# Second tile's input and forget products moved into the first tile's output stage

### What does this kernel compute?

```python
mod = silu(c) @ w_ada + b_ada                       # (B, 6*1024): shift, scale, gate for two sub-layers
u = rmsnorm(h, norm_mix_w) * (1 + sc_a) + sh_a
q, f, v, g, p = split(u @ w_in)                     # 5 x 512 columns
# group A: gated linear recurrence, 4 heads, state 128x128, chunks of 32
forget = lb + (1 - lb) * sigmoid(f); k = 1 - forget; b = cumsum(log(forget)) inside a chunk
scores = (silu(q) * exp(b - b_ref)) . (k * exp(b_ref - b)), causal
S = exp(b_last) * S + (k * exp(b_last - b))^T v     # from chunk to chunk
o = rmsnorm(scores v + (silu(q) * exp(b)) S) * silu(g)
# group B: trailing means over 2, 4, 8, 16 tokens minus the token, a 128x128 map per group
h = h + gt_a * (concat(o, pooled) @ w_out)
u = rmsnorm(h, norm_mlp_w) * (1 + sc_m) + sh_m
h = h + gt_m * (square(relu(u @ w_up)) @ w_down)    # width 4096
return rmsnorm(h)
```

### What was edited?

In tile 0's output stage the state products of block j+1 (`chain(0, j + 1)`) stand ahead of block j's output product. Behind the first half of the output projection stand tile 1's transposes (`n1_tr`), behind the second half its four forget products (`f_mm`); ScalarE and VectorE get tile 1's norm, evacuation, tanh and forget in the matching places. Since `ucT` is still in use there, tile 1's modulated input lies in rows 16 to 23 of `hidT`. The homes of the `w_ada` blocks move accordingly, block 7 is loaded behind the four `w_out` pieces instead of ahead of them, and up pieces 0 to 3 instead of 0 and 1 are kept in `hidT` outside the ring. Two of tile 1's `w_in` pieces are loaded earlier, and up pieces 2, 3 and 12, 13 swap the tile in which they are stored to the scratch.

```diff
-        first_plain = {... "wup": 0 if 2 <= pc < 12 else 1, ...}[kind]
+        first_plain = {... "wup": 0 if 4 <= pc < 14 else 1, ...}[kind]
...
-    for i, p in enumerate(ring):
-        p.slot = 8 + i if i < 2 else (i - 2) % 8
+    early = use[0][:2] + use[0][8:10]
+    for i, p in enumerate(early):
+        p.slot = 8 + i
+    for i, p in enumerate([p for p in ring if p not in early]):
+        p.slot = i % 8
...
-            return (wsl[i], 0) if i < 8 else (hidT, (24 + 4 * (i - 8)) * TT)
+            return (wsl[i], 0) if i < 8 else (hidT, (24, 28, 8, 12)[i - 8] * TT)
...
         def ada_home(hb):
-            return (u2T, 0) if hb % 4 == 3 else (hidT, hb % 4 * 8 * TT)
+            return (u2T, 0) if hb in (3, 6) else (hidT, (0, 8, 16, 0, 0, 8, 0, 0, 8, 24)[hb] * TT)
+
+        def urow(t, k, off=0, n=TT):
+            return V(hidT, (16 + k) * TT + off, [[1, n]]) if t == 1 else V(ucT, k * TT + off, [[1, n]])
+
+        def tr1_bank(t, kp):
+            return (4, 5, 7, 4)[kp] if t == 1 else 4 + kp
...
 # TensorE, tile 0
             for j in range(4):
-                chain(0, j)
-                if j == 0: ...
-                else:
-                    mean_mm(0, j - 1)
                 if j > 1:
                     for g in range(4):
                         fold(j - 2, g)
+                if j < 3:
+                    chain(0, j + 1)
                 out_mm(0, j)
-            mean_mm(0, 3)
+                mean_mm(0, j)
             ada_cols(6, 6)
             ada_cols(7, 6)
             c_stage(0, 0, 4)
+            for kp in range(4):
+                n1_tr(1, kp)
             ada_cols(8, 6)
             ada_cols(9, 6)
             c_stage(0, 4, 8)
+            for h in range(4):
+                f_mm(1, h)
             for kp in range(4):
                 n2_tr(0, kp)
...
                 if t == 0:
                     ups(0, 0, 4)
                     done = 4
-                    for kp in range(4):
-                        n1_tr(1, kp)
-                for h in range(4):
-                    f_mm(n, h)
+                else:
+                    for h in range(4):
+                        f_mm(n, h)
                 for h in range(4):
                     q_mm(n, h)
...
 # GpSimd's queue
             ada_load(4)
             ada_load(5)
             ada_load(6)
-            ada_load(7)
             for i in (11, 13, 10, 12):
                 load(q, mix_piece(0, i))
+            ada_load(7)
             ada_load(8)
             ada_load(9)
+            for i in (2, 3):
+                q.wait_ge("ada", 9)
+                load(q, up_piece(0, i))
+            for i in (0, 1):
+                q.wait_ge("ada", 10)
+                load(q, up_piece(0, i))
             for p in RING:
-                if p.cast and not p.kept:
+                if p.cast and p.slot < 8 and not p.kept:
                     load(q, p)
...
 # SyncE's queue
-            for i in range(4, 6):
+            for i in range(4, 8):
                 load(q, mix_piece(1, i))
```

More of the change, by code:

```diff
@@ L79, in __init__ @@
         self.ring, self.n, self.tile, self.kind, self.pc = ring, n, tile, kind, pc
-        first_plain = {"win": 0, "wout": 0, "wup": 0 if 2 <= pc < 12 else 1, "wdn": (1, 2, 3, 2)[pc % 4], "gate": 0}[kind]
+        first_plain = {"win": 0, "wout": 0, "wup": 0 if 4 <= pc < 14 else 1, "wdn": (1, 2, 3, 2)[pc % 4], "gate": 0}[kind]
         self.cast = tile <= first_plain
@@ L258, in build_nc @@
         sems(*["tp1_%d" % i for i in range(4)], *["tp2_%d" % i for i in range(4)], *["tk%d" % i for i in range(4)])
-        sems(*["wc%d" % i for i in range(10)], *["wl%d" % i for i in range(8)], *["ws%d" % i for i in range(10)], *["da%d" % i for i in range(4)])
+        sems(*["wc%d" % i for i in range(12)], *["wl%d" % i for i in range(8)], *["ws%d" % i for i in range(10)], *["da%d" % i for i in range(4)])
         def cast(t, dt, off, dims):
@@ L449, in n1_tr @@
             def n1_tr(t, kp):
-                bk = 4 + kp
+                bk = tr1_bank(t, kp)
                 q.wait_ge("idn", 16)
                 if t == 1:
-                    q.wait_ge("tA2", kp + 1)
-                    q.wait_ge("tD2", kp + 1)
+                    q.wait_ge("og", 8)
+                    if kp == 2:
+                        q.wait_ge("foldA", 8)
+                    if kp == 3:
+                        q.wait_ge("tA1", 5)
+                        q.wait_ge("tD1", 5)
                 if t > 1:
@@ L467, in n2_tr @@
                     q.wait_ge("A2", 3)
+                    q.wait_ge("fqr", 8 + kp + 1)
                 else:
@@ L479, in project @@
                 landed(p)
-                if place < 4:
+                if t == 1 and place < 4:
+                    q.wait_ge("tA1", 8)
+                    q.wait_ge("tD1", 8)
+                    q.wait_ge("A2", 1)
+                elif place < 4:
                     q.wait_ge("ca", 16 * t)
@@ L486, in project @@
                     q.wait_ge("fqr", 8 * t + place - 3)
+                    if t == 1:
+                        q.wait_ge("tA2", place - 3)
+                        q.wait_ge("tD2", place - 3)
                 for k in range(8):
@@ L489, in project @@
                         uc_ready(t, k // 4)
-                    ins = e.matmul(pb[bk][:], lhsT=W8(p.slot, k, off, 128), rhs=row(ucT, k), start=k == 0, stop=k == 7)
+                    ins = e.matmul(pb[bk][:], lhsT=W8(p.slot, k, off, 128), rhs=urow(t, k), start=k == 0, stop=k == 7)
                 return ins
@@ L509, in g_mm @@
                 for k in range(8):
-                    ins = e.matmul(pb[bk][:], lhsT=W8(p.slot, k, (h % 2) * 128, 128), rhs=row(ucT, k), start=k == 0, stop=k == 7)
+                    ins = e.matmul(pb[bk][:], lhsT=W8(p.slot, k, (h % 2) * 128, 128), rhs=urow(t, k), start=k == 0, stop=k == 7)
                 ins.then_inc(S["g"], 1)
@@ L517, in token_mm @@
                     for k in range(8):
-                        ins = e.matmul(V(pb[bk], half * 256, [[1, 256]]), lhsT=V(ucT, k * TT + j * 128, [[1, 128]]),
+                        ins = e.matmul(V(pb[bk], half * 256, [[1, 256]]), lhsT=urow(t, k, j * 128, 128),
                                        rhs=W8(p.slot, k, 0, 256), start=k == 0, stop=k == 7)
@@ L738, in _ @@
             g_mm(0, 3)
-            for j in range(4):
-                chain(0, j)
[L741 to L745, removed]
-                else:
-                    mean_mm(0, j - 1)
+            chain(0, 0)
+            gate0(0)
+            gate0(1)
+            for i in range(4):
+                pool_mm(0, i)
+            for j in range(4):
                 if j > 1:
@@ L890, in evac1 @@
                 q.wait_ge("tr1", 4 * t + kp + 1)
-                run(row(ucT, k), pbb(4 + kp, 0, [[1, 512]]), AF.Identity, "tA1", bias=V(modT, k * 4 + b, [[1, 1]]),
+                run(urow(t, k), pbb(tr1_bank(t, kp), 0, [[1, 512]]), AF.Identity, "tA1", bias=V(modT, k * 4 + b, [[1, 1]]),
                     scale=V(A1, k * 4 + b, [[1, 1]]))
@@ L1061, in _ @@
             for j in range(4):
+                sq1(1, j)
+                if j % 2:
+                    rst1(1, j // 2)
+            for kp in range(4):
+                evac1(1, kp)
+            for j in range(4):
                 sq2(0, j)
@@ L1064, in _ @@
                     rst2(0, j // 2)
+            for h in range(4):
+                tanh_f(1, h)
             for kp in range(4):
@@ L1072, in _ @@
                 if t == 0:
[L1073 to L1076, removed]
                     hids(0, 0, 4)
                     done = 4
[L1079 to L1082, removed]
+                else:
+                    for h in range(4):
+                        tanh_f(n, h)
                 ln_f(n, 0)
@@ L1260, in evac1 @@
                 q.wait_ge("tA1", 4 * t + kp + 1)
-                ts(row(ucT, k), pbb(4 + kp, 512, [[1, 512]]), V(A1, k * 4 + b, [[1, 1]]), V(modT, k * 4 + b, [[1, 1]]),
+                ts(urow(t, k), pbb(tr1_bank(t, kp), 512, [[1, 512]]), V(A1, k * 4 + b, [[1, 1]]), V(modT, k * 4 + b, [[1, 1]]),
                    ALU.mult, ALU.add, "tD1")
@@ L1462, in _ @@
             gated_out(0, 3)
-            for i in range(6):
+            for i in range(4):
                 mix_add(0, i)
+            for j in range(4):
+                xn1(1, j)
+            for kp in range(4):
+                evac1(1, kp)
+            mix_add(0, 4)
+            mix_add(0, 5)
             mods(6, 10, 6, 10, "A2")
@@ L1470, in _ @@
                 xn2(0, j)
+            forget(1, 0)
+            forget(1, 1)
             for kp in range(4):
@@ L1478, in _ @@
                 if t == 0:
-                    for j in range(4):
-                        xn1(1, j)
                     relus(0, 0, 4)
                     done = 4
-                    for kp in range(4):
-                        evac1(1, kp)
-                    for h in range(4):
+                    for h in range(2, 4):
                         forget(1, h)
@@ L1615, in ada_load @@
```

(6 more changed lines are left out.)

### Where does the old version spend its time?

One profiled execution on the slowest core, in us unless ns is written; L12 is line 12 of the kernel. 1 busy time (PEld: TensorE's weight loads), 2 busy tenths in 40 slices (PEclk: granted clock), 3 DMA queues, 4 the chain that ended last, 5 costly groups with the idle time before them and its releaser, 6 DMA issues.

```text
span 2841.6 us, 48690 instructions; the slowest of 8 cores (2832.4 to 2841.6 us)
## 1 busy us (share of the span) xinstructions
PE 2734.0 (96%) x16568; PEld 1381.0 (49%) x16568; DVE 1764.6 (62%) x3390; ACT 1294.8 (46%) x2303; POOL 55.3 (2%) x106
## 2 busy tenths in 40 slices
PE   4588999999999999999999999999999999999997
PEld 3344454554545445454544545455454545545443
DVE  3555566474766757576575756757486675748542
ACT  4455354362554526255362635536263553616231
POOL 1001100000000000000000000000000000000000
PEclk9689999999999999999999999999999999999999
DMA  9959859678577757656675765667576566765552
GB/s 183 201 146 222 175 166 237 168 231 201 187 198 226 234 185 232 181 179 197 188 247 180 233 188 177 200 193 234 183 227 187 183 207 190 235 182 195 164 192 97
DMA packets 266097, 556.28 MB, mean 196 GB/s; under 512 B 139376, under 2 KB 139504, under 8 KB 264576
## 3 DMA queue, kind: packets, MB, share of 16 engines
q1 hardware_dynamic: 225816, 403.08, 45.9%
q0 software_dynamic: 14544, 57.25, 12.4%
q10 hardware_dynamic: 25496, 92.83, 10.0%
HBM read 522.21 MB, written 57.70 MB: 204 GB/s over the span
## 4 chain that ended last, share of the span: by engine, by line
PE 90%; DMA 7%; ACT 1%; DVE 1%; issue 1%; POOL 0%; another core or an unknown queue 0%; DVEq 0%; ACTq 0%; POOLq 0%; SPq 0%
PE pb L691 30%; PE pb L679 29%; PE pb L490 8%; PE pb L518 8%; PE pb L659 8%; PE pb L510 4%; DMA hidT<-w_ada 2%; DMA wsl<-w_down 1%; DMA wsl<-w_up 1%; DMA u2T<-w_ada 1%; DMA wup_s<-wsl 1%; PE pb L626 1%; PE pb L578 1%; PE pb L605 1%; PE pb L544 1%
## 5 line engine op out<-in xcount | busy, mean ns | idle before, releaser
L679 PE MATMUL pb<-u2T,wsl 128*128 128x512 bf16 x4064 | 927.8, 380 | 1.4 <-DMA wsl<-w_up 1.4
L691 PE MATMUL pb<-wsl,hidT 128*128 128x512 bf16 x4096 | 902.8, 380 | 10.5 <-DMA wsl<-w_down 6.3
L691 PEld LDWEIGHTS pb<-wsl,hidT 128*128 128x128 bf16 x4096 | 397.1, 98 | 493.0 <-issue 26.8
L679 PEld LDWEIGHTS pb<-u2T,wsl 128*128 128x128 bf16 x4064 | 387.1, 98 | 437.2 <-issue 5.1
L1211 DVE TENSOR_SCALAR pb<-pb 128x512 f32<-128x512 f32 x512 | 346.2, 696 | 213.5 <-PE pb L679 210.9
L843 ACT ACTIVATE hidT<-pb 128x512 bf16<-128x512 f32 x512 | 298.5, 594 | 283.6 <-DVE pb L1211 282.6
L843 ACT ACT_TABLE_LOAD x98 | 125.7, 1283 | 580.0 <-PE pb L490 535.1
L1205 DVE TENSOR_TENSOR pb<-pb,gbc 128x512 f32<-128x512 f32 x256 | 178.5, 697 | 340.3 <-PE pb L691 297.0
L1218 DVE SCALAR_TENSOR_TENSOR S<-S,decs,pb 128x128 f32<-128x128 f32 x1024 | 286.6, 343 | 58.2 <-ACT Sbf L843 27.1
L518 PE MATMUL pb<-wsl,ucT 128*128 128x256 bf16 x2048 | 244.9, 273 | 2.3 <-ACT vtok L843 1.3
L490 PE MATMUL pb<-ucT,wsl 128*128 128x512 bf16 x1024 | 227.9, 384 | 7.1 <-ACT ucT L843 6.8
(11 more groups left out here) (127 smaller groups left out, 2029.1 us busy)
## 6 DMA issues: line engine op xcount, KB each, us to landing
wsl<-wup_s SPq DMA_DIRECT2D x234, 512.0 KB, 4.6
wsl<-wdn_s SPq DMA_DIRECT2D x208, 512.0 KB, 5.0
wsl<-win_s SPq DMA_DIRECT2D x146, 512.0 KB, 3.8
xh<-x ACTq DMA_DIRECT2D x60, 512.0 KB, 11.1
wsl<-wout_s SPq DMA_DIRECT2D x60, 512.0 KB, 5.6
out<-xh ACTq DMA_DIRECT2D x60, 512.0 KB, 7.0
wsl<-w_down POOLq DMA_DIRECT2D x48, 512.0 KB, 10.9
fg<-x ACTq DMA_DIRECT2D x28, 512.0 KB, 10.8
```

What stands on the lines that cost most here:

```text
L679: ins = e.matmul(pb[m % 4][:], lhsT=W8(p.slot, k, (m % 2) * 128, 128), rhs=row(u2T, k), start=k == 0, stop=k == 7)
L691: ins = e.matmul(pb[j][:], lhsT=V(hidT, k * TT + j * 128, [[1, 128]]), rhs=W4(p.slot, k % 4), start=k == 0, stop=k == 31)
```

### How fast was the old version?

| what | value |
|---|---|
| median of 3 executions | 2849.45 us |
| profiled execution's own time | 2843.14 us |
| its span, slowest core | 2841.6 us |
| spans of the eight cores | 2832.4 to 2841.6 us |
| TensorE busy | 2734.0 us (96%) |
| VectorE busy | 1764.6 us (62%) |
| ScalarE busy | 1294.8 us (46%) |
| TensorE on the chain that ended last | 90% |
| DMA on that chain | 7% |

### Faster or slower?

The edit saved 0.73% of the run time.

The changed kernel took 2831.54 us (median of 7 executions), the kernel before 2851.06 us in the runs beside it: a ratio of 0.9927, 95% interval 0.9915 to 0.9939, or 20.8 us less. (The ratio leaves out executions of over 3100 us; in the changed kernel's three, the cores of one die ran at a lower clock.) In a later run of both kernels side by side the ratio was 0.9927 again, 0.9913 to 0.9940.

What follows compares the result with a forecast made beforehand. TensorE was taken to bound the kernel behind 300 us, with weight loads deciding whether the gain survives. About 13 us less about 3 leaves about 10, plus 2 to 3: 2837 us predicted, range 2826 to 2847 us.

Steps and rivals of the forecast that it cites:

- the weight loads: From 160 to 200 us DMA has a gap; loads should advance about as much as TensorE, so no gain of their own.
- about 13 us taken out: Behind the first up products: tile 1's 1.97 us transposes, 3.47 us evacuation wait and some 7.5 us of forget products go.
- busy throughout: Behind the first 300 us TensorE never waits, so time saved early should reach the end unless weight loads take it back.
- 3 us against the gain: Tile 0's second transposes now stand behind the forget products instead of starting while those would run: about 3 us lost, an estimate.
- should land at about the same time: Last conditioning block, products at 147.40 us before: loads ahead of it carry the same bytes, so no delay was counted.
- The earlier logarithms: Tile 1's logarithms start earlier, which was to gain 2 to 3 us more.
- The state products a block ahead: Tile 0's output stage: they shorten a 6.94 us stall, counted at nothing because TensorE still waits for the last conditioning block.
- The strongest way to the other side: Up pieces 0 and 1 land late, casts stall TensorE again, and the kernel takes about 2856 us; no separate chance given.

### Why was the prediction right, and where its sum was off?

The forecast was 2837 us, 12 us less than before, because tile 1's transposes and forget products leave the stretch behind the first up products. The direction and this mechanism held, and the measured 2831.54 us lies in the stated range. But the gain was 20.8 us. By the traces the start gave 6 us of the forecast 12, and the weight loads, which the sum counted at nothing, carry 12 us as long as the rest stands. That the two errors went opposite ways helped the time into the range; that part is luck.

**The main cause.** Tile 1's transposes and forget products fill time in which TensorE had to wait anyway. With these alone put back the kernel was 4.6 us faster than before instead of 20.8 us (7 us without one long execution of the five), so they carry some 14 to 16 us as long as the rest stands. By the traces, tile 1's first value product then starts at 197.2 us instead of 186.4 us, 10.8 us later. From the first up product to tile 1's first value product it was 29.2 us before and 14.3 us after: the "about 13 us taken out" were 14.9 us.

**The second cause, and the term that was mis-sized.** The prediction let the weight loads advance "about as much as TensorE" and so counted nothing for them. They advance more: TensorE comes to them earlier and still waits less. In the kernel before it stood 5.6 us on the gate weights (the `w_ada` pieces that come through the ring) near 265 us and 5.4 us on a down piece near 475 us (medians over cores); in two runs of the whole change it was 1.0 and 2.1 us on the first, 1.9 and 2.5 us on the second. The prediction called TensorE "busy throughout" behind 300 us, and so passed over the second wait. These are the lines of it on the slowest core, before and then in the two runs of the change:

```profile
479.72 3.57 PE L691 MATMUL pb<-wsl,hidT 128*128 128x512 bf16 x8 [5.33 <-DMA wsl<-w_down]
```

```profile
471.15 3.33 PE L713 MATMUL pb<-wsl,hidT 128*128 128x512 bf16 x8 [4.71 <-DMA wsl<-w_down]
```

```profile
467.46 1.89 PE L713 MATMUL pb<-wsl,hidT 128*128 128x512 bf16 x8 [1.92 <-DMA wsl<-w_down]
```

With only the loads put back (two up pieces in the ring again, their old storing tile, two early loads fewer) the kernel was 8.6 us faster than before: 12 us are lost, although its start was as early. TensorE then stood 6.4 us on the gate weights and 6.7 us on the down piece. The gap in DMA from 160 to 200 us (0.55 and 0.41 busy before, 0.98 and 0.83 after, slowest cores) is what the early loads use.

Early products without the loads gave 8.6 us, loads without the early products 4.6 to 7 us, both 20.8 us, which is more than the sum. A part of the difference can be named: without the early products tile 1's first value product comes 4.8 us later than before (197.2 against 192.4 us), 3.2 us of it because the last block of conditioning weights lands later (below), and with them this wait is filled. Whether the two help each other beyond that, the intervals do not say.

**Inside the loads.** With the two up pieces back in the ring but the new choice of storing tile the kernel was 12.5 us faster than before. So the pieces outside the ring, with the two early loads, are worth 8 us beside the rest; the storing tile about 4 us, which the intervals do not separate from nothing. It takes two stores away that stand just ahead of tile 1's down pieces: in the kernel before, alone, it cut that wait from 5.4 to 3.0 us. The prediction did not see this part of the change at all.

**The price at the start.** The prediction set 3 us against the gain for tile 0's second transposes behind the forget products. The first up product came 8.9 us later (163.2 to 172.2 us, medians). Of these, 2.9 us lie behind the start of the output projection's second half, where the prediction had its 3 us (with the early products put back 2.0 us are there too, so this match may be chance). The other 6.0 us lie ahead of it (147.9 to 153.9 us), where it counted nothing, because the last block of conditioning weights (`w_ada`) "should land at about the same time". That step failed: the block landed at 152.1 us instead of 146.9 us. Its new home holds input weights that have to be stored first. In the kernel before, the load goes out at 98.96 us on the slowest core; with the early products put back it follows the end of that store, and the load itself takes no longer (first the kernel before, then that run):

```profile
98.96 48.30 DMA hidT<-w_ada
```

```profile
78.74 24.86 DMA win_s<-hidT
...
104.13 46.27 DMA hidT<-w_ada
```

Tile 1's transposes stand ahead of the block's products and wait for VectorE (2.48 us at 147.24 us on the slowest core), but the block lands only 1.2 us before its products start, so they can add little to the delay.

**The earlier logarithms.** They were to give 2 to 3 us. The two waits that they could have shortened stand unchanged, 1.24 and 1.29 us ahead of tile 1's first scores and value copies, so this term is nothing. In all the start gives 14.9 less 8.9, or 6.0 us (192.4 to 186.4 us), not 12; the loads made up for it, and more.

**What held.** The state products a block ahead were counted at nothing: with their old order the ratio was 0.9932 against 0.9927. The strongest way to the other side, up pieces 0 and 1 landing late, did not show: on the slowest core the first up product waited 1.20 us, for ScalarE and not for a load.

**What stays open.** The traces account for 12 us of the 21, since the profiled execution of before ran 6 to 9 us faster than its timed ones; why it did, and where, is not known. At the start little seems to be missing: with only the storing tile changed, in an execution of usual length, tile 1's first value product starts at 193.4 us, 1.0 us from the 192.4 us of before.

### What carries over to other kernels?

A product that is moved into a wait of TensorE is worth its whole length only if the weights behind it come earlier by as much: look at the DMA share in the stretch that follows, and at what the loading queue waits for (here a slot whose reader had run late). When a change moves work and loads together, take each out alone, and ask what each run still pays: here the two losses add up to more than the gain, in part because the moved homes of the conditioning weights make a wait at the start (the load lands 3.2 us later with the products put back) that the moved products fill. Price what stands in front of a moved product as well, and every buffer that moves with it: here a new home that had to be stored first made a load land 5.2 us later, and all that stands behind it in TensorE's order came later too.

### What did the runs show of the hardware?

A wait costs more than its length, because the clock falls in it. With the two up pieces back in the ring TensorE waited 8.14 us, and the eight matmuls behind it took 3.57 us; in one run of the whole change the wait was 1.92 us and the eight took 1.89 us. These are windows with the granted clock in the last column but two, for the first of these and then for the second:

```profile
460.00:480.00 20.00, 11.34 (x60) 4.80 (x60) 5.68 (x15) 3.90 (x7) 2.12 (x4) 0.83 1.02 241
```

```profile
460.00:480.00 20.00, 18.08 (x102) 8.38 (x101) 11.89 (x23) 3.74 (x7) 2.85 (x5) 1.00 0.93 204
```

The clock was 0.83 in the mean, a mix of 2.4 and 1.2 GHz, against 1.00, all at 2.4 GHz. In the other run of the whole change a wait of 4.71 us was enough: the same eight matmuls took 3.33 us. The Trainium skill, "TensorE: Matmul & The Clock Gate", section "HAM oscillation — how this bites in real kernels", says that a long wait for DMA lets the clock fall, so that the next products start slow; the trace agrees, with 0.83 against 1.00.

A store of 512 KB took nearly four times as long in a stretch in which DMA was full. In the kernel before, the store of an up piece that delayed tile 1's down piece took 18.64 us, from 448.26 us on, with DMA 1.00 busy from 440 to 460 us; the store of another up piece, at 369.8 us, took 4.95 us, with DMA 0.86 busy from 369 to 379 us. The stretch of the long store, with the loads of GpSimd's queue ahead of it and behind it:

```profile
432.19 16.01 DMA wsl<-w_up
...
448.26 18.64 DMA wup_s<-wsl
...
467.43 12.15 DMA wsl<-w_down
```

The Trainium skill, "DMA: Bandwidth & Descriptors", section "Issuing engines are not separate DMA queues", says that transfers issued by different engines run on the same 16 DMA engines and interleave; the 18.64 us beside 4.95 us agree with that, though no run here takes the loads away from that store.
